# A two-layer streaming encoder on one core: the attention steps get packed second-half transposes, a values product in quarters, and another place for their transposes, taps and channel sums

## The chip, the cores and the metric

One Trainium2 chip, one core. The metric is device time in microseconds (us) of one execution. TensorE does the matrix products (its weight loads are shown apart), VectorE and ScalarE the work on vectors, GpSimd and SyncE only move data here.

## The reference, cut to what matters

```
for each of 2 layers:
    xn = rmsnorm(x); proj = xn @ w_in            # q, k, v, short conv, Conformer GLU, three gates
    s  = q . k over a band of keys;  p = softmax(s, with one sink per head);  o = p @ v
    y_attn = o @ w_attn_out
    y_sc   = (b * conv3(c * h)) @ w_sc_out
    y_cf   = silu(layernorm(conv31(a * sigmoid(g)))) @ w_cf_out
    x += (g_attn*y_attn + g_sc*y_sc + g_cf*y_cf) @ w_o
    x += conv_ffn(rmsnorm(x))                     # up, conv3, silu*gate, down
```

592 tokens (16 meta, 512 prompt, 64 sample), 1024 channels, 16 query heads on 2 key heads of width 64. A chunk of 64 queries sees up to 192 keys; there are 10 chunks, and two key heads, so 20 attention items for each layer.

## The kernel before

Channels lie on partitions. Every large product is made of **panels**: 128 output channels, 8 **units** of 6 matmuls (`unit`, line 384) that take weights split into a high and a low part (`w_hi` made by ScalarE in `high`, line 579; `w_lo` by VectorE in `low`, line 832). A panel's weights are split while the panel before it runs: ScalarE waits until the panel two back is finished, converts, and VectorE subtracts after it. There are 174 panels a layer, in a fixed order.

Attention runs inside the 17 panels that begin with the Conformer's projection `N_CF`. A counter `u` runs over their units (8 to a panel). `divmod(u - SHADE, SLOT)`, with SHADE 8 and SLOT 6, gives the **step** i and the place k in it: at each place every engine adds its piece of attention ahead of that unit. All three queues are strictly in the order of the code. Item i of the step goes through:

- TensorE `scores` (line 428, k=0), into banks 4 and 5, which exist once;
- VectorE `maxima` (lines 944 to 953, k=0): maximum of the scores and the sink;
- ScalarE `exps` (lines 656, 662, k=3): exponentials of 4 head groups, with their sums;
- VectorE `divided` (lines 958 to 963, k=5): sums, reciprocal, multiplication;
- one step later TensorE `turn_first` (line 442, k=1), 4 transposes of the first 128 keys into bank 6, ScalarE `copy_first` (line 672, k=2), then for chunks of more than 128 keys (items 4 to 19) TensorE `turn_rest` (line 453, k=3), 4 transposes of the rest (16 or 64 keys) into the same bank, ScalarE `copy_rest` (line 681, k=4, behind `exps` of the next item);
- TensorE `values` (line 468, k=5): probabilities times values into bank 7, in two column halves of the array;
- two steps later ScalarE `outputs_hi` (line 689, k=0) and VectorE `outputs_lo` (line 972, k=1), which empty bank 7.

VectorE also makes the **taps** of the 31-wide convolution in this stretch (line 1012, 2 instructions each, from u=33 on at every fourth unit), and at a panel's start `low` and, after every second panel, `glu` (line 993). ScalarE makes `high` and, after every second panel, `gate` (line 606), which needs another function table than `exps`, so a table load stands before each of the two.

Further on, in the panels `N_OS`, the layer norm over channels is done: VectorE adds the tiles (`tile_sum`, line 1085), TensorE sums over partitions with a matrix of ones (`channel_sum`, line 396, for "mean" and "var"), ScalarE and VectorE carry on by a table `plan` indexed by the panel.

Of the kernel before, what the change touches and what calls it, by code (L numbers as in the profile page):

```python
# [55 lines left out]
O_SQ, O_SS = 3488, 4732  # L56
O_P, O_PT1, O_PT2, O_SG = 3488, 5024, 6048, 7072
O_CT, O_CH, O_CV, O_BT = 0, 1184, 2376, 3564
# [9 lines left out]
SHADE, SLOT = 8, 6  # L68
TAPS_STEP = 4


def tile_uses():

    count, uses = [0] * 4, {}

    def take(key, s):
        uses[key] = (s, count[s])
        count[s] += 1
    for l in range(DEPTH):
        take((l, N_K), 0)  # L80
        take((l, "n1"), 2)
        take((l, N_V), 1)
        for m in range(KT):
            take((l, N_Q + m), m % 2)
        for m in range(KT):
            take((l, N_CF + 2 * m), 0)
            take((l, N_CF + 2 * m + 1), 1)
        for m in range(KT):
            take((l, N_OA + 2 * m), m % 2)
            take((l, N_OA + 2 * m + 1), 2 + m % 2)  # L90
        for m in range(KT):
            take((l, N_SC + 3 * m), m % 2)
            take((l, N_SC + 3 * m + 1), 2)
            take((l, N_SC + 3 * m + 2), 3)
        a = 0
        for m in range(KT):
            take((l, N_OS + 2 * m), a % 2)
            a += 1
            if m in (1, 4):
                take((l, "mean" if m == 1 else "var"), a % 2)  # L100
                a += 1
            take((l, N_OS + 2 * m + 1), 2 + m % 2)
        for m in range(KT):
            take((l, N_OC + 2 * m), m % 2)
            take((l, N_OC + 2 * m + 1), 2 + m % 2)
        for m in range(KT):
            take((l, N_WO + m), 2 + m % 2)
        take((l, "n2"), 0)
        for t0, n, p0 in PARTS:
            for m in range(n):  # L110
                take((l, p0 + 2 * m), (m + 1) % 2)
                take((l, p0 + 2 * m + 1), 2 + m % 2)
            for m in range(KT):
                take((l, p0 + 2 * n + m), 2 + m % 2)
    take((DEPTH, "n1"), 2)
    return uses
# [46 lines left out]
def encoder(nc, weights, xt, vecs, consts, kcache, vcache, cfhist, spill, y, kp, vp, scp, cfp, ffp, ks, vs):  # L163
# [75 lines left out]
    q_cos, q_sin, q_rot = sem("q_cos"), sem("q_sin"), sem("q_rot")  # L239
    vt_ps, vv_done = sem("vt_ps"), sem("vv_done")  # L240
    s_done, mx_done, nm_done, ds_done = sem("s_done"), sem("mx_done"), sem("nm_done"), sem("ds_done")
# [78 lines left out]
    def _(pool):  # L320
# [10 lines left out]
        for l in range(DEPTH):  # L331
# [10 lines left out]
            pool.dma_start(VV[:, 7, 0, :], vcache[l, :, :]).then_inc(cache_in, 16)  # L342

            pool.wait_ge(kd_in, (l + 1) * 128)
            pool.wait_ge(cache_in, (l + 1) * 32)
# [28 lines left out]
    def _(pe):  # L374
# [56 lines left out]

        def turn_first(l, i):
            g, v, n1 = l * ITEMS + i, i % N_KV, keys_of(i)[0]
            pe.wait_ge(pn_done, g + 1)
            if g:
                pe.wait_ge(pt1_done, g)
            if rests(l, i):
                pe.wait_ge(pt2_done, rests(l, i))
            for x in range(4):
                e, i2 = divmod(x, 2)  # L440
                p = O_P + 768 * v + 192 * x
                last = nc.tensor.transpose(PS[0:n1, 6, 256 * i2 + 128 * e:256 * i2 + 128 * e + 128], scr[:, p:p + n1], ident)  # L442
            last.then_inc(t1_done, 1)

        def turn_rest(l, i):
            g, v, n2 = l * ITEMS + i, i % N_KV, keys_of(i)[1]
            if not n2:
                return
            pe.wait_ge(pt1_done, g + 1)
            for x in range(4):  # L450
                e, i2 = divmod(x, 2)
                p = O_P + 768 * v + 192 * x + 128
                last = nc.tensor.transpose(PS[0:n2, 6, 256 * i2 + 128 * e:256 * i2 + 128 * e + 128], scr[:, p:p + n2], ident)  # L453
            last.then_inc(t2_done, 1)

        def values(l, i):
            c, v = divmod(i, N_KV)
            g, (n1, n2), vt = l * ITEMS + i, keys_of(i), v_tile(c)
            pe.wait_ge(pt1_done, g + 1)
            if n2:  # L460
                pe.wait_ge(pt2_done, rests(l, i) + 1)
            if g:
                pe.wait_ge(ol_done, g)
            for j, (nn, o) in enumerate(((n1, O_PT1), (n2, O_PT2))):
                if nn:
                    for i2 in range(2):
                        p = o + 512 * v + 256 * i2
                        last = nc.tensor.matmul(PS[64 * i2:64 * i2 + 64, 7, 0:256], VV[0:nn, vt, j, 64 * v:64 * v + 64],  # L468
                                                scr[0:nn, p:p + 256], start=(j == 0), stop=(j == 1 or not n2))
            last.then_inc(o_done, 1)  # L470

        def attention_at(l, u):
            i, k = divmod(u - SHADE, SLOT)
            if k == 0 and 0 <= i < ITEMS:
                scores(l, i)
            if 1 <= i <= ITEMS:
                if k == 1:
                    turn_first(l, i - 1)
                if k == 3:
                    turn_rest(l, i - 1)  # L480
                if k == 5:
                    values(l, i - 1)

        for l in range(DEPTH):
# [45 lines left out]
            for m in range(KT):  # L530
                panel(l, N_OS + 2 * m, XN)
                if m == 1:
                    pe.wait_ge(mean_sum, l * 7 + 7)
                    channel_sum((l, "mean"), O_LS, CF_OUT)
                if m == 4:
                    pe.wait_ge(sq_sum, l * 27 + 18)
# [34 lines left out]
    def _(act):  # L571
# [46 lines left out]
        for l in range(DEPTH):  # L618
# [56 lines left out]
            def copy_rest(i):  # L675
                g, v, n2 = l * ITEMS + i, i % N_KV, keys_of(i)[1]
                if not n2:
                    return
                act.wait_ge(t2_done, rests(l, i) + 1)
                act.wait_ge(o_done, g - 1)  # L680
                nc.scalar.activation(scr[0:n2, O_PT2 + 512 * v:O_PT2 + 512 * v + 512], PS[0:n2, 6, :], ACT.Copy) \
                    .then_inc(pt2_done, 1)

            def outputs_hi(i):
# [3 lines left out]
                for e in range(2):  # L688
                    last = nc.scalar.activation(bh[:, 4 * v + e:4 * v + 4:2, q0:q0 + 64],
                                                PS[:, 7, 128 * e:128 * e + 128].rearrange("p (n j) -> p j n", j=2), ACT.Copy)  # L690
                last.then_inc(oh_done, 1)

            def attention_at(u):
# [3 lines left out]
                if k == 2 and 1 <= i <= ITEMS:  # L697
                    copy_first(i - 1)
                if k == 3 and 0 <= i < ITEMS:
                    exps(i)  # L700
                if k == 4 and 1 <= i <= ITEMS:
                    copy_rest(i - 1)

# [46 lines left out]
            def branch_hi(m):  # L750
# [3 lines left out]

            plan = {2: (mean, (0,)), 4: (ln_square, (0, 1)), 5: (ln_square, (2, 3, 4)), 6: (ln_square, (5, 6, 7)),
                    8: (ln_root, (0,)), 11: (silu, (0, 1)), 12: (silu, (2, 3)), 13: (silu, (4, 5, 6, 7))}
            for p in range(2 * KT):
# [64 lines left out]
    def _(dve):  # L822
# [44 lines left out]
        for l in range(DEPTH):  # L867
# [64 lines left out]
            for m in range(KT):  # L932
                low(W + N_Q + m + 2)
                if m == 2:
                    value_tiles(0)
                    value_tiles(1)
                if m:
                    rotation(m - 1)
# [16 lines left out]
            def divided(i):  # L955
                g, v, nk = l * ITEMS + i, i % N_KV, chunk_span(i // N_KV)[2]
                dve.wait_ge(p_done, g + 1)
                V.tensor_tensor(sums[:, v, :], sums[:, v, :], es[:, v, :], ALU.add).then_inc(den_done, 1)
                dve.wait_ge(den_done, g + 1)
                V.reciprocal(rinv[:, v, :], sums[:, v, :]).then_inc(rinv_done, 1)  # L960
                dve.wait_ge(rinv_done, g + 1)
                p = view(O_P + 768 * v, 768).rearrange("p (x n) -> p x n", x=4)[:, :, 0:nk]
                V.tensor_tensor(p, p, rinv[:, v, :].rearrange("p (x o) -> p x o", o=1).to_broadcast([128, 4, nk]), ALU.mult) \
                    .then_inc(pn_done, 1)

            def outputs_lo(i):
# [3 lines left out]
                for e in range(2):  # L970
                    t = slice(4 * v + e, 4 * v + 4, 2)
                    last = V.tensor_tensor(bl[:, t, q0:q0 + 64],
                                           PS[:, 7, 128 * e:128 * e + 128].rearrange("p (n j) -> p j n", j=2),
                                           f(bh[:, t, q0:q0 + 64]), ALU.subtract)
                last.then_inc(ol_done, 1)

            def attention_at(u):
                i, k = divmod(u - SHADE, SLOT)
                if k == 0 and 0 <= i < ITEMS:
                    maxima(i)  # L980
                if k == 1 and 2 <= i < ITEMS + 2:
                    outputs_lo(i - 2)
# [33 lines left out]
            for u in range(2 * KT * KT + KT):  # L1016
# [5 lines left out]
                attention_at(u)  # L1022
                if u > 4 * KT and u % TAPS_STEP == 2:
                    taps(1)

# [73 lines left out]
            def ln_scale(m):  # L1099
                V.tensor_tensor(acc[:, m, :], acc[:, m, :], view(O_LR, CF_OUT), ALU.mult).then_inc(ln_mul, 1)  # L1100

            plan = {0: (tile_sum, (1, 2, 3, 4, 5)), 1: (tile_sum, (6, 7)), 3: (ln_center, (0, 1, 2, 3)),
                    4: (ln_center, (4, 5, 6, 7)), 5: (ln_add, (0, 1, 2)), 6: (ln_add, (3, 4, 5)), 7: (ln_add, (6, 7)),
                    9: (ln_rsqrt, (0,)), 10: (ln_scale, (0, 1, 2, 3)), 11: (ln_scale, (4, 5, 6, 7))}
            for p in range(2 * KT):
# [239 lines left out]
```

## Time and profile before

| | |
|---|---|
| time, median of 3 runs | 2525.44 us (2523.45 to 2526.25) |
| the profiled execution's own time | 2528.57 us |
| its span, first to last instruction | 2527.3 us |
| TensorE busy | 2425.9 us, 96% |
| VectorE, ScalarE busy | 1612.9 us (64%), 898.9 us (36%) |
| mean granted TensorE clock | 0.982 of full |

The profiled execution stands 3.1 us above the median and 1.3 us above its own span; 128.5 to 296.54 us is the first layer from step 4's scores to the end of the last values product. A TensorE that is busy all the time is not one at its full rate: matmuls overlap, and the clock has two levels.

### The profile page before, as it was taken

What the parts mean: (1) busy time and instruction counts of PE and PEld (TensorE: products, weight loads), DVE (VectorE), ACT (ScalarE), POOL (GpSimd) and SP (SyncE); (2) the same over time, 40 slices, a digit from 0 to 9 for tenths busy, and PEclk for the clock granted to TensorE, in tenths of its full rate; (3) what the DMA queues carried; (4) which work ended last, traced back from release to release, by engine and by line L of the source; (5) the groups of instructions that cost most, each with busy time, mean ns of one, the idle gap of its engine ahead of it and who ended that gap; (6) DMA issues with size and microseconds to landing.
All of it is one profiled execution on the core that took longest, in us unless ns stands there. A gap on an engine that the chain in (4) does not pass through costs nothing.

```text
span 2527.3 us, 41322 instructions
## 1 busy us (share of the span) xinstructions
PE 2425.9 (96%) x17474; PEld 2355.8 (93%) x17474; DVE 1612.9 (64%) x2327; ACT 898.9 (36%) x1704; POOL 38.9 (2%) x69
## 2 busy tenths in 40 slices
PE   6998999999999999999999889999999999999997
PEld 6976899998999999999988778999899999999997
DVE  6565699885534663645765566988854356546367
ACT  4354422223523432423434453222234234324243
POOL 2000000000000000000010000000000000000000
PEclk9998999999999999999999899999999999999999
DMA  5211122222232222222241112222222322222222
GB/s 192 85 43 34 55 84 82 78 84 67 89 105 89 83 77 84 82 78 84 94 131 63 43 43 63 76 83 82 78 69 92 108 81 84 79 81 84 77 82 90
DMA packets 58057, 205.79 MB, mean 81 GB/s; under 512 B 8430, under 2 KB 8494, under 8 KB 57614
## 3 DMA queue, kind: packets, MB, share of 16 engines
q1 hardware_dynamic: 54704, 191.56, 22.9%
q0 software_dynamic: 3168, 11.58, 1.5%
q8 instruction: 138, 2.26, 0.4%
q14 instruction: 47, 0.39, 0.0%
HBM read 192.09 MB, written 8.50 MB: 79 GB/s over the span
## 4 chain that ended last, share of the span: by engine, by line
PE 91%; DVE 4%; issue 2%; ACT 1%; DMA 1%; SPq 1%; DVEq 0%; ACTq 0%
PE ps L384 86%; PE ps L468 2%; PE ps L428 1%; DVE cf_acc L1012 1%; PE ps L442 1%; DVE w_lo L832 1%; PE ps L453 1%; PE ps L396 0%; DMA scratch<-scratch 0%; DVE xn_hi_lo L880 0%; ACT w_hi L579 0%; DVE scratch L1085 0%; DMA x_q_merged<-in_xt 0%; DVE scratch L876 0%; DVE x_q_merged L1204 0%
## 5 line engine op out<-in xcount | busy, mean ns | idle before, releaser
L384 PE MATMUL ps<-xn_hi_lo,w_hi 128*128 128x304 f32 (+1 forms) x7552 | 1368.2, 304 | 22.7 <-DVE w_lo L832 11.1
L384 PEld LDWEIGHTS ps<-xn_hi_lo,w_hi 128*128 128x128 f32 x7552 | 1127.9, 190 | 52.7 <-issue 36.3
L384 PE MATMUL ps<-xn_hi_lo,w_lo 128*128 128x304 f32 x3776 | 825.0, 300 | 0.0
L832 DVE TENSOR_TENSOR w_lo<-raw,w_hi 128x1024 fp32r<-128x1024 f32 x348 | 426.1, 1224 | 571.5 <-ACT w_hi L579 570.7
L579 ACT ACTIVATE w_hi<-raw 128x1024 fp32r<-128x1024 f32 x348 | 369.1, 1061 | 1162.3 <-PE ps L384 1161.6
L384 PEld LDWEIGHTS ps<-xn_hi_lo,w_lo 128*128 128x128 f32 x3776 | 612.4, 190 | 0.0
L384 PE MATMUL ps<-branch_hi_lo,w_hi 128*128 128x304 f32 (+1 forms) x2944 | 524.7, 300 | 3.8 <-DVE branch_hi_lo L1159 1.6
L384 PEld LDWEIGHTS ps<-branch_hi_lo,w_hi 128*128 128x128 f32 x2944 | 437.5, 188 | 7.1 <-issue 2.8
L1012 DVE SCALAR_TENSOR_TENSOR cf_acc<-glu,vec,cf_acc 128x622 f32<-128x622 f32 x480 | 383.9, 861 | 0.0
L384 PE MATMUL ps<-branch_hi_lo,w_lo 128*128 128x304 f32 x1472 | 319.2, 298 | 0.0
L384 PEld LDWEIGHTS ps<-branch_hi_lo,w_lo 128*128 128x128 f32 x1472 | 236.5, 189 | 0.0
L1163 DVE SCALAR_TENSOR_TENSOR scratch<-scratch,vec 128x594 f32<-128x594 f32 x176 | 147.2, 836 | 18.7 <-ACT scratch L789 12.1
L1141 DVE TENSOR_TENSOR x_q_merged<-x_q_merged,ps 128x592 f32<-128x592 f32 x64 | 49.3, 771 | 165.4 <-PE ps L384 165.1
L789 ACT ACTIVATE scratch<-scratch,vec 128x594 f32<-128x594 f32 x88 | 69.9, 794 | 154.7 <-DVE scratch L1169 154.7
L384 PE MATMUL ps<-merged_hi_lo,w_hi 128*128 128x304 f32 (+1 forms) x512 | 90.8, 299 | 0.3
L384 PEld LDWEIGHTS ps<-merged_hi_lo,w_hi 128*128 128x128 f32 x512 | 75.8, 188 | 0.7 <-issue 0.7
L944 DVE TENSOR_REDUCE score_max<-ps 128x4 f32<-128x768 f32 (+3 forms) x40 | 32.6, 816 | 63.9 <-PE ps L428 63.8
L1169 DVE TENSOR_TENSOR scratch<-scratch,ps 128x528 f32<-128x528 f32 (+1 forms) x176 | 72.9, 456 | 0.0
L468 PE MATMUL ps<-scratch 128*64 128x256 f32 (+3 forms) x288 | 47.8, 425 | 25.7 <-issue 25.7
L662 ACT ACTIVATE scratch<-ps,neg_max 128x192 f32<-128x192 f32 (+3 forms) x160 | 59.9, 387 | 0.0
L468 PEld LDWEIGHTS ps<-scratch 128*64 128x64 f32 (+3 forms) x288 | 15.4, 139 | 47.2 <-issue 47.2
L384 PE MATMUL ps<-merged_hi_lo,w_lo 128*128 128x304 f32 (+1 forms) x256 | 55.5, 298 | 0.0
(117 smaller groups left out, 1319.9 us busy)
## 6 DMA issues: line engine op xcount, KB each, us to landing
raw<-in_weights SPq DMA_DIRECT2D x348, 512.0 KB, 3.5
spill<-x_q_merged POOLq DMA_DIRECT2D x2, 2368.0 KB, 9.6
x_q_merged<-spill POOLq DMA_DIRECT2D x16, 296.0 KB, 3.2
x_q_merged<-in_xt SPq DMA_DIRECT2D x4, 592.0 KB, 8.7
out_y<-x_q_merged SPq DMA_DIRECT2D x8, 296.0 KB, 2.2
scratch<-scratch SPq DMA_DIRECT2D x72, 18.5 KB
scratch<-scratch SPq DMA_DIRECT2D x8, 132.0 KB, 2.3
con<-in_consts SPq DMA_DIRECT2D x1, 592.0 KB, 11.9
```

The lines of the kernel that those rows point to most:

```text
L384: last = nc.tensor.matmul(to[:, t0:t1], a[:, w % 2, wk], both[:, part, k, t0:t1], start=(k == 0 and j == 0), stop=(k == nk - 1 and j == 2))
L428: last = nc.tensor.matmul(scores_ps(nk)[:, e, i2, :], QI[h, 2 * v + i2, 2 * q0:2 * q0 + 128], KD[h, v, k0:k0 + nk], start=True, stop=True)
L468: last = nc.tensor.matmul(PS[64 * i2:64 * i2 + 64, 7, 0:256], VV[0:nn, vt, j, 64 * v:64 * v + 64], scr[0:nn, p:p + 256], start=(j == 0), s ...
L579: nc.scalar.activation(wh[:, w % 2, :], raw[:, w % 2, :], ACT.Copy).then_inc(hi_done, 1)
L662: last = nc.scalar.activation(scr[:, O_P + 768 * v + 192 * x:O_P + 768 * v + 192 * x + nk], scores_ps(nk)[:, x // 2, x % 2, :], ACT.Exp, b ...
L789: nc.scalar.activation(dst, src[:, 0:S_OUT], ACT.Identity, bias=0.0, scale=col(l, "ffw", m * 3)) \
L832: V.tensor_tensor(wl[:, w % 2, :], raw[:, w % 2, :], f(wh[:, w % 2, :]), ALU.subtract).then_inc(lo_done, 1)
L944: V.tensor_reduce(mx[:, v, :], scores_ps(nk), AX.X, ALU.max).then_inc(mx_done, 1)
L1012: V.scalar_tensor_tensor(acc[:, t, :], src, col(l, "cfw", t * CF_K + k), acc[:, t, :], ALU.mult, ALU.add).then_inc(tap[g], 1)
L1141: V.tensor_tensor(X[:, m, :], X[:, m, :], ps((l, n0 + m)), ALU.add).then_inc(out[USES[(l, n0 + m)][0]], 1)
L1163: V.scalar_tensor_tensor(dst, src[:, k:k + S_OUT], col(l, "ffw", m * 3 + k), dst, ALU.mult, ALU.add) \
L1169: last = V.tensor_tensor(dst[:, o:o + w_], view(O_RF + t0_, w_), ps(key)[:, t0_:t0_ + w_], ALU.mult)
```

## The change

The second part of the keys (`O_PR`) gets a place of its own, in which VectorE writes the two heads of a pair side by side (64 keys each), zeroed once a layer; so 2 transposes of 128x128 replace 4 of 128x64, and go to bank 7, columns 256 to 511. The values product is done in pieces of 128 columns: heads e=0 to bank 7, e=1 to bank 6; of the rests each piece sits in one quarter of the array, for which GpSimd copies the second values to partitions 64 to 127 (`v_twice`). Bank 6 and 7 now hold outputs and transposes, and all transposes of an item stand at k=2 and wait for `ol_done` of the item before. ScalarE's `copy_rest` stands right behind `copy_first`. The taps stand at k=1, ahead of `outputs_lo`, and in odd steps also at k=2 (26 taps, as before). The channel sums of mean and variance stand one tile m (two panels) later, and their plans with them.

```
+            pool.wait_ge(vv_done, 2 * l + 2)
+            pool.dma_start(VV[64:80, 0, 1, :], VV[0:16, 0, 1, :]).then_inc(v_twice, 16)
+            pool.dma_start(VV[64:128, 1:8, 1, :], VV[0:64, 1:8, 1, :]).then_inc(v_twice, 16)
...
-        def turn_first(l, i):
+        def turn(l, i):
             pe.wait_ge(pn_done, g + 1)
             if g:
-                pe.wait_ge(pt1_done, g)
-            if rests(l, i):
-                pe.wait_ge(pt2_done, rests(l, i))
+                pe.wait_ge(ol_done, g)
             for x in range(4):
...
-        def turn_rest(l, i):
...
+            if n2:
+                for i2 in range(2):
+                    p = O_PR + 256 * v + 128 * i2
+                    last = nc.tensor.transpose(PS[:, 7, 256 + 128 * i2:384 + 128 * i2], scr[:, p:p + 128], ident)
+                last.then_inc(t2_done, 1)
...
         def values(l, i):
-            if g:
-                pe.wait_ge(ol_done, g)
-            for j, (nn, o) in enumerate(((n1, O_PT1), (n2, O_PT2))):
...
+            for e in range(2):
+                for i2 in range(2):
+                    p = O_PT1 + 512 * v + 256 * i2 + 128 * e
+                    last = nc.tensor.matmul(PS[64 * i2:64 * i2 + 64, 7 - e, 0:128], VV[0:n1, vt, 0, 64 * v:64 * v + 64],
+                                            scr[0:n1, p:p + 128], start=True, stop=not n2)
+            for e, i2 in ((0, 0), (1, 1), (0, 1), (1, 0)) if n2 else ():
+                r, p = slice(64 * e, 64 * e + n2), O_PT2 + 256 * v + 128 * i2
+                last = nc.tensor.matmul(PS[64 * i2:64 * i2 + 64, 7 - e, 0:128], VV[r, vt, 1, 64 * v:64 * v + 64],
+                                        scr[r, p:p + 128], start=False, stop=True)
...
-                if k == 1:
-                    turn_first(l, i - 1)
-                if k == 3:
-                    turn_rest(l, i - 1)
+            if k == 2 and 1 <= i <= ITEMS:
+                turn(l, i - 1)
...
# ScalarE
                 if k == 2 and 1 <= i <= ITEMS:
                     copy_first(i - 1)
+                    copy_rest(i - 1)
                 if k == 3 and 0 <= i < ITEMS:
                     exps(i)
-                if k == 4 and 1 <= i <= ITEMS:
-                    copy_rest(i - 1)
...
# VectorE
+                if u > 4 * KT and (k == 1 or (k == 2 and i % 2)):
+                    taps(1)
                 if k == 1 and 2 <= i < ITEMS + 2:
                     outputs_lo(i - 2)
...
-                if u > 4 * KT and u % TAPS_STEP == 2:
-                    taps(1)
...
-                if m == 1:
+                if m == 2:
                     pe.wait_ge(mean_sum, l * 7 + 7)
```

VectorE's queue in step 14 of the first layer, before (L944 to L953 `maxima`, L972 `outputs_lo`, L1012 a tap, L832 `low`, L993 `glu`, L958 the start of `divided`):

```order
L944 TENSOR_REDUCE score_max<-ps 128x4 [waits s_done]
L950 SCALAR_TENSOR_TENSOR neg_max<-score_max,neg_sink 128x4 [waits p_done,mx_done]
L953 TENSOR_TENSOR sink_diff<-neg_max,neg_sink 128x4 [waits nm_done]
L972 TENSOR_TENSOR branch_hi_lo<-ps,branch_hi_lo 128x2x64 [waits oh_done]
L972 TENSOR_TENSOR branch_hi_lo<-ps,branch_hi_lo 128x2x64
L1012 SCALAR_TENSOR_TENSOR cf_acc<-glu,vec,cf_acc 128x622 [waits tap0] x2
L832 TENSOR_TENSOR w_lo<-raw,w_hi 128x1024 [waits hi_done,panel_done]
L993 TENSOR_TENSOR glu<-scratch,ps 128x528 [waits panel_done,tile_out0]
L993 TENSOR_TENSOR glu<-scratch,ps 128x64
L958 TENSOR_TENSOR exp_sums<-exp_sums,sink_exp 128x4 [waits p_done]
```

The same step in the changed kernel, whose line numbers differ (L938 to L947 `maxima`, L1016 a tap, L974 `outputs_lo`, L825 `low`, L997 `glu`, L954 to L964 `divided`):

```order
L938 TENSOR_REDUCE score_max<-ps 128x4 [waits s_done]
L944 SCALAR_TENSOR_TENSOR neg_max<-score_max,neg_sink 128x4 [waits p_done,mx_done]
L947 TENSOR_TENSOR sink_diff<-neg_max,neg_sink 128x4 [waits nm_done]
L1016 SCALAR_TENSOR_TENSOR cf_acc<-glu,vec,cf_acc 128x622 [waits tap0] x2
L974 TENSOR_TENSOR branch_hi_lo<-ps,branch_hi_lo 128x2x64 [waits oh_done]
L974 TENSOR_TENSOR branch_hi_lo<-ps,branch_hi_lo 128x2x64
L825 TENSOR_TENSOR w_lo<-raw,w_hi 128x1024 [waits hi_done,panel_done]
L997 TENSOR_TENSOR glu<-scratch,ps 128x528 [waits panel_done,tile_out0]
L997 TENSOR_TENSOR glu<-scratch,ps 128x64
L954 TENSOR_TENSOR exp_sums<-exp_sums,sink_exp 128x4 [waits p_done]
L961 TENSOR_TENSOR scratch<-scratch,inv_den 128x4x128 [waits rinv_done]
L964 TENSOR_TENSOR scratch<-scratch,inv_den 128x2x64 x2
```

The tap has moved from behind `outputs_lo` to ahead of it, and the multiplication of `divided` has become three. TensorE's queue in the same step before, its units (L384) left out (one of them after L428, two after L442, two after L453; L468 is `values`):

```order
L428 MATMUL ps<-scratch,x_q_merged 128x192 [waits p_done]
L428 MATMUL ps<-scratch,x_q_merged 128x192 x3
...
L442 MATMUL ps<-con,scratch 128x128 [waits pt2_done,pt1_done,pn_done]
L442 MATMUL ps<-con,scratch 128x128 x3
...
L453 MATMUL ps<-con,scratch 64x128 [waits pt1_done]
L453 MATMUL ps<-con,scratch 64x128 x3
...
L468 MATMUL ps<-scratch 64x256 [waits ol_done,pt2_done,pt1_done]
L468 MATMUL ps<-scratch 64x256 x3
```

And in the changed kernel (two units after L430, the scores; three after the transposes L443 and L448; L462 and L466 are `values`):

```order
L430 MATMUL ps<-scratch,x_q_merged 128x192 [waits p_done]
L430 MATMUL ps<-scratch,x_q_merged 128x192 x3
...
L443 MATMUL ps<-con,scratch 128x128 [waits ol_done,pn_done]
L443 MATMUL ps<-con,scratch 128x128 x3
L448 MATMUL ps<-con,scratch 128x128 x2
...
L462 MATMUL ps<-scratch 64x128 [waits pt2_done,pt1_done]
L462 MATMUL ps<-scratch 64x128 x3
L466 MATMUL ps<-scratch 64x128 x4
```

The wait for `ol_done` has moved from `values`, five units behind the scores, to the transposes, two units behind them.

## Rows read from the trace of the kernel before

**Rows 1.** TensorE's waits from 128.5 to 296.6 us: total, times, longest.

```profile
PE ps L468 <- issue: 12.9, 10, 2.8
PE ps L453 <- ACT scratch L672: 7.3, 4, 2.8
```

**Rows 2.** Stretches: length, each engine's busy time (instructions), granted clock, DMA.

```profile
128.50:296.54 168.04, 147.78 (x999) 121.50 (x998) 106.35 (x209) 84.95 (x242) 1.77 (x2) 0.93 0.13 42
...
128.50:135.52 7.02, 7.02 (x54) 6.13 (x53) 5.20 (x13) 4.08 (x15) 0.00 (x0) 1.00 0.25 75
157.10:165.28 8.18, 8.18 (x61) 6.83 (x61) 6.60 (x13) 2.76 (x11) 0.00 (x0) 1.00 0.16 59
```

**Rows 3.** All engines in order of time, steps 10 to 13 of the first layer.

```profile
209.13 0.60 PE L442 MATMUL ps<-con,scratch 128*128 128x128 f32 x4
...
209.77 0.60 ACT L672 ACTIVATE scratch<-ps 128x512 f32<-128x512 f32 x1 [0.92 <-PE ps L442]
...
213.58 0.59 ACT L681 ACTIVATE scratch<-ps 64x512 f32<-64x512 f32 x1
...
214.27 1.23 PE L468 MATMUL ps<-scratch 128*64 128x256 f32 x8 [0.85 <-issue]
```

**Rows 4.** TensorE in order of time, step 7 of the first layer.

```profile
157.10 0.92 PE L428 MATMUL ps<-scratch,x_q_merged 64*128 64x192 f32 x8
157.95 0.81 PE L384 MATMUL ps<-xn_hi_lo,w_hi 128*128 128x304 f32 x4
...
158.88 0.60 PE L442 MATMUL ps<-con,scratch 128*128 128x128 f32 x4
159.23 0.79 PE L384 MATMUL ps<-xn_hi_lo,w_hi 128*128 128x304 f32 x4
...
160.12 0.70 PE L384 MATMUL ps<-xn_hi_lo,w_hi 128*128 128x304 f32 x4
...
160.94 0.60 PE L453 MATMUL ps<-con,scratch 128*64 128x128 f32 x4
```

**Rows 5.** TensorE after a long wait, steps 10 and 11.

```profile
193.22 1.69 PE L468 MATMUL ps<-scratch 128*64 128x256 f32 x8 [2.84 <-issue]
...
196.62 1.65 PE L428 MATMUL ps<-scratch,x_q_merged 64*128 64x192 f32 x8
```

**Rows 6.** The two channel sums of the first layer's norm, each with the panel behind it.

```profile
573.70:589.20 15.50, 9.45 (x54) 8.73 (x55) 6.92 (x9) 2.41 (x4) 0.00 (x0) 0.78 0.21 68
621.80:629.40 7.60, 7.60 (x55) 7.31 (x54) 1.23 (x1) 3.86 (x5) 0.00 (x0) 1.00 0.21 71
```

**Rows 7.** TensorE and VectorE, step 13 of the first layer.

```profile
217.30 0.81 PE L384 MATMUL ps<-xn_hi_lo,w_hi 128*128 128x304 f32 x4
217.41 0.96 DVE L944 TENSOR_REDUCE score_max<-ps 128x4 f32<-128x768 f32 x1 [2.31 <-PE ps L428]
...
218.69 1.63 DVE L1012 SCALAR_TENSOR_TENSOR cf_acc<-glu,vec,cf_acc 128x622 f32<-128x622 f32 x2
...
220.24 0.48 DVE L972 TENSOR_TENSOR branch_hi_lo<-ps,branch_hi_lo 128x128 fp32r<-128x128 f32 x2
```

**Rows 8.** The panel start in step 8, as before.

```profile
166.13 0.81 PE L384 MATMUL ps<-xn_hi_lo,w_hi 128*128 128x304 f32 x4
...
167.69 0.95 DVE L944 TENSOR_REDUCE score_max<-ps 128x4 f32<-128x768 f32 x1
```

**Rows 9.** ScalarE and VectorE around the panel start in step 6.

```profile
150.91 0.20 ACT L656 ACTIVATE sink_exp<-sink_diff 128x4 f32<-128x4 f32 x1
...
153.29 1.06 ACT L579 ACTIVATE w_hi<-raw 128x1024 fp32r<-128x1024 f32 x1 [0.58 <-PE ps L384]
...
155.59 0.83 DVE L993 TENSOR_TENSOR glu<-scratch,ps 128x528 f32<-128x528 f32 x2
156.34 0.15 DVE L958 TENSOR_TENSOR exp_sums<-exp_sums,sink_exp 128x4 f32<-128x4 f32 x1
...
156.74 0.96 DVE L963 TENSOR_TENSOR scratch<-scratch,inv_den 128x768 f32<-128x768 f32 x1
```

## What the change should do to the time, and why

> **What bounds the kernel now.** TensorE is busy for 96% of the span, so only its waits, its own work and its clock count. The waits view says where it waits: in the attention stretch of a layer 14 times, 20.2 us together, ahead of the values product (L468) and of the second transposes (L453) [rows 1]. Order of time shows why: ScalarE's copy of the rests ends at 213.58 + 0.59 = 214.17, the product starts 0.1 later, after 0.85 us of idling [rows 3]. The copies are late because the exponentials, a panel's `high` and a gate with its table load stand ahead of them in ScalarE's queue.
>
> The stretch from step 4 to the last product takes 168.0 us [rows 2]. Without waits it would be: step 4 7.0; the 14 steps 5 to 18 at 8.18, the length of step 7, where TensorE never idles [rows 2], 114.5; step 19 8.18 and after it five units (a unit is 160.94 - 160.12 = 0.82 [rows 4]), two sets of transposes (0.47 each) and a product (1.4), together 14.6. That makes 136.1. Of the remaining 31.9, 20.2 are the waits; I put the last 11.7 down to the clock, whose mean is 0.93 in the stretch and 1.00 in step 7 [rows 2]: after a wait of 2.84 the product takes 1.69 in place of 1.23 and the scores behind it 1.65 in place of 0.92 [rows 3 to 5], the 1.2 GHz level. The stretch has four waits of 2.8 (two for each of the two lines [rows 1]), so each costs 2.9 us more in slow work.
>
> A second place: the channel sum of the mean and the panel behind it take 15.5 us, that of the variance with its panel 7.6 [rows 6]. The mean waits for VectorE and then runs slow: 7.9 us a layer.
>
> **The change part by part**, each for one layer.
>
> *Transposes.* Four take 158.88 to 159.23 from the first start to the next unit, 0.117 apiece [rows 4]. Two of 128 columns replace four in 16 items: 16 x 0.23 = 3.7 us saved.
>
> *Values.* The first half keeps its columns (256 for each column half of the array, now in pieces of 128). In the second half two passes of 256 columns become two of 128, if the four quarters run side by side; at 0.9 ns a column (0.117 / 128) that is 0.23, less some for more weight loads: I take 0.2, bounds 0 and 0.3. 16 x 0.2 = 3.2. The Trainium skill (TensorEngine Tiling, Key Properties) says that tiles load and multiply independently but that changing the tiling mode drains the engine. The steps before and after change mode equally often, so the drain stays; by its "up to 2x" on the whole second half the term would be 0.3, 1.6 us a layer more.
>
> Work left over: 136.1 - 3.7 - 3.2 = 129.2.
>
> *Mean and variance later.* The mean is asked for two panels (13 us, a panel being 8 units) after where it waited 7.9, and its last additions move by one panel only; nothing in VectorE's queue grows there. The LN plan moves as a whole by two panels; its last SiLUs then stand in the final panel, ahead of the conversions for the first Conformer output panel, which TensorE reaches a gate panel (6.5) later. Saved: 7.9, bounds 6 and 8.
>
> *Free pieces.* The two GpSimd copies run during the q panels, some 40 us ahead of the first product; if they were late the first product alone would wait. The memset and the split multiplication (0.96 for 768 elements [rows 9], now about 0.65 + 2 x 0.25) lengthen VectorE by 0.2 a step, where it idles for ScalarE anyway.
>
> *The copy of the rests ahead of the exponentials.* It takes away the waits of rows 1 as they stand: the products then find their copies 1.5 us early. The 20.2 us go.
>
> *The transposes' new wait.* They need `ol_done` of the item before, since its outputs now lie in bank 6. Take scores ending at s (the next unit's start). TensorE is ready for the transposes at s + 0.93 (157.95 to 158.88 [rows 4]) + 0.82 = s + 1.75. VectorE in the new order does reduction and two small operations, then a tap, then `outputs_lo`. Before, odd steps with a tap at k=0 had just this order: 217.30 is s, the reduction starts at 217.41, the tap at 218.69, the outputs run from 220.24 to 220.72 [rows 7], which is s + 3.42. With 0.07 for the signal the transposes start at s + 3.49 and TensorE idles **1.75 us in a plain step**. What stands behind this wait: six transposes, two copies, the exponentials, the sums; with it the step is 8.18 - 0.43 + 1.75 = 9.5 long.
>
> Panel starts make it longer, since `low` is in VectorE's queue and waits for `high`:
> - Start at k=0 (steps 8, 16): the reduction comes at 167.69 - 166.13 = s + 1.56 [rows 8] in place of 0.11, so 1.45 more: 3.2. With a `glu` as well (0.75 (155.59 to 156.34 [rows 9])): 3.95 in step 12; 3.7 in step 4, whose reduction is shorter by 0.2. In step 20 there are no scores: 2.3 from `high` to `glu` [rows 9], 0.75, tap 1.55, outputs 0.48, against two units: 3.5.
> - Start at k=4 (steps 6, 10, 14, 18): the exponentials now wait for the transposes. Copies start at s + 3.49 + 0.64 (209.13 to 209.77 [rows 3]) = 4.15, take 0.55 + 0.35, the exponentials 1.8 (from 150.91 to 0.58 ahead of 153.29 [rows 9]): 6.85. Only then `high`; 2.3 later (9.15) `glu` or the division; with `glu` 9.9, plus 1.4 for the division (156.34 to 157.70, and the split [rows 9]): 11.3, without 10.55. The next reduction is due at 9.5 + 0.1. So steps 7 and 15 wait 1.7 more (3.5), steps 11 and 19 0.95 more (2.7).
> - Start at k=2 (5, 9, 13, 17): `high` and gate pass while TensorE waits; nothing added.
>
> Sum of 17 waits: eight plain (5, 6, 9, 10, 13, 14, 17, 18) 14.0; 8 and 16 6.4; 4, 12, 20 11.2; 7 and 15 7.0; 11 and 19 5.4: **44.0**, against 20.2.
>
> *Clock.* Before, waits of 2.8 dropped it each time. Nine of the new waits are 2.7 or longer (4, 7, 8, 11, 12, 15, 16, 19, 20), four pairs of them next to each other, so that the second finds TensorE partly slow already (it then arrives later and waits less). I count eight at 2.9: 23. Bounds: 11.7 as before; all 17 at 2.9, 49.
>
> **Sum** for a layer: 129.2 + 44.0 + 23 = 196.2 against 168.0: +28.2; mean -7.9: +20.3. Two layers: +40.6. The profiled execution's 2528.57 becomes 2569; it stood 3.1 above the median, so the timed median becomes 2525.4 + 40.6 = **2566 us**.
>
> **Rivals.**
> 1. *The clock does not drop more than before* (a wait broken by transposes or met at another phase leaves it up): 11.7 in place of 23. For it: drops so far come after long waits alone. Against: more waits are long. 2566 - 22.6 = 2543. Chance 0.17.
> 2. *The clock drops after nearly every wait.* For it: 1.75 in each step is much idling in one place, where before most steps had under 1. Against: before, steps with shorter waits ran on at full clock, as step 13 [rows 3, 7]. 49 in place of 23: 2566 + 52 = 2618. Chance 0.14.
> 3. *Faster: the waits stay plain.* If VectorE caught up behind each panel start, all 17 waits would be 1.75 (29.8), none long enough to slow the clock: 129.2 + 29.8 = 159.0, 9.0 less than before, and 7.9 of the mean: 2525 - 34 = 2491. The point where it turns: waits and clock together under 168.0 - 129.2 + 7.9 = 46.7 a layer. Against it: the reduction at s + 1.56 is in the trace [rows 8]. Chance 0.08.
> 4. *The change does what it sets out to do*, with transposes not held at all, because outputs are done before TensorE comes: waits and slow clock vanish, 168.0 - 129.2 + 7.9 = 46.7 a layer, 2432. Against: s + 3.42 is later than s + 1.75, and VectorE's queue can't be passed. Chance 0.02.
> 5. *The quarters don't run side by side*: 6.4 us more, 2572, within the forecast.
>
> **How the numbers follow.** The forecast (with 5) has 0.56, and about 0.03 is left for cases between 3 and the forecast that come out level. About 0.2% (5 us) is what a measurement of this kernel can tell. Slower: 0.56 + 0.17 + 0.14 = 0.87, less 0.01 for the edge of rival 1; faster 0.10; same 0.04. Forecast's own range: waits 44 by 15% (13 us on two layers) and one or two drops either way (12): 2548 to 2586. For 8 in 10 the range takes in rival 1 with its 2543 and part of rival 2, whose drops are all at full price only at its end: 2538 to 2606.
>
> **What the profile after would show.** Right: the wait ahead of the transposes (`turn`) as TensorE's largest, 80 to 90 us over both layers, released by VectorE's `outputs_lo`; plain steps near 9.5 us with one gap of 1.75 two units after the scores; no wait at the values product; scores of 1.6 in more steps; no wait at the mean's sum, and that panel 7.6 long. The attention stretch near 196 us. Wrong: transposes starting less than 2 us after the scores' end, or a stretch under 176 us; a new wait at the values product or at the scores would mean that I misjudged ScalarE's queue; a wait at the first Conformer output panel, that the moved plan costs something.

## The result, and the profile after

The changed kernel takes **2546.97 us** (median of 4 runs, 2542.35 to 2547.95) against 2525.27 (2523.45 to 2526.25) in the same session: ratio **1.0083, interval 1.0066 to 1.0101**, slower by 21.7 us. The forecast was 2566 within 2538 to 2606, slower at 0.86: sign and range hold, the size is about half.

First the page of the changed kernel: span, then busy time and share of each engine.

```profile
span 2546.7 us, 41837 instructions
...
PE 2417.9 (95%) x17698; PEld 2365.5 (93%) x17698; DVE 1617.2 (64%) x2393; ACT 890.9 (35%) x1704; POOL 41.5 (2%) x73
```

TensorE is busy for 8.0 us less than before, in a span that is 19.4 us longer, so it stands still more. TensorE's waits over the whole span (what is waited for: total, times, longest):

```profile
PE ps L443 <- DVE branch_hi_lo L974: 80.6, 34, 3.8
...
PE ps L398 <- DVE scratch L833: 5.2, 2, 2.8
```

One line answers to both of [rows 1]: the transposes (L443) wait for `outputs_lo` (L974), 17 times a layer. Nothing waits at the values product (L462, L466). At the channel sums (L398) only the other norm's wait (L833) is left. The same view of the first layer's stretch alone:

```profile
PE ps L443 <- DVE branch_hi_lo L974: 40.8, 17, 3.8
```

Next, stretches of the changed kernel: length, busy time (instructions) of PE, PEld, DVE, ACT, POOL, granted clock, DMA. The first two are the attention stretch (step 4's scores to the end of the last product) of the first and the second layer, the third is the channel sum of the first layer's mean with the panel behind it:

```profile
129.98:314.87 184.89, 143.99 (x1100) 125.25 (x1099) 109.07 (x242) 81.20 (x242) 1.77 (x2) 0.93 0.13 39
1384.21:1572.73 188.52, 148.59 (x1100) 130.13 (x1099) 109.08 (x242) 81.44 (x242) 1.78 (x2) 0.90 0.12 38
...
604.36:611.96 7.60, 7.60 (x54) 7.31 (x53) 1.23 (x1) 2.28 (x3) 0.00 (x0) 1.00 0.21 71
```

The same stretches before took 168.04 [rows 2] and, in the second layer:

```profile
1377.00:1545.03 168.03, 147.94 (x1000) 121.48 (x999) 106.44 (x209) 84.94 (x242) 1.77 (x2) 0.93 0.13 42
```

So the account of the two profiled executions is: +16.9 and +20.5 in the two stretches, and the spans differ by 19.4, so everything else gives back 17.9. The mean's panel shows most of that: 15.50 [rows 6] became 7.60.

A plain step (10, first layer) of the changed kernel, all engines in order of time (start, duration, engine, operation, idle time before and who ended it):

```profile
196.25 0.81 PE L386 MATMUL ps<-xn_hi_lo,w_hi 128*128 128x304 f32 x4
196.37 0.96 DVE L938 TENSOR_REDUCE score_max<-ps 128x4 f32<-128x768 f32 x1 [1.40 <-PE ps L430]
...
197.64 1.64 DVE L1016 SCALAR_TENSOR_TENSOR cf_acc<-glu,vec,cf_acc 128x622 f32<-128x622 f32 x2
197.73 0.44 PE L386 MATMUL ps<-xn_hi_lo,w_lo 128*128 128x304 f32 x2
...
199.19 0.48 DVE L974 TENSOR_TENSOR branch_hi_lo<-ps,branch_hi_lo 128x128 fp32r<-128x128 f32 x2
...
199.82 0.63 PE L443 MATMUL ps<-con,scratch 128*128 128x128 f32 x4 [1.66 <-DVE branch_hi_lo L974]
...
203.05 0.66 PE L462 MATMUL ps<-scratch 128*64 128x128 f32 x8
203.63 0.21 PEld L466 LDWEIGHTS ps<-scratch 64*64 64x64 f32 x8 [0.17 <-issue]
203.63 0.45 PE L466 MATMUL ps<-scratch 64*64 64x128 f32 x8
204.01 0.81 PE L386 MATMUL ps<-xn_hi_lo,w_hi 128*128 128x304 f32 x4
```

Scores end at s = 196.25. TensorE's two units run out, while VectorE does the reduction, the tap and only then the outputs, which end at 199.67, s + 3.42. The product takes 203.05 to 204.01. The wait column says 1.66, but it counts from the modelled end of the last matmul (197.73 + 0.44 = 198.17); the next instruction would have started at s + 1.75 = 198.00, so a step loses 0.17 more than that column says.

A panel start at k=0 (step 8), VectorE's queue:

```profile
175.96 1.23 DVE L825 TENSOR_TENSOR w_lo<-raw,w_hi 128x1024 fp32r<-128x1024 f32 x1 [3.22 <-ACT w_hi L574]
177.11 0.95 DVE L938 TENSOR_REDUCE score_max<-ps 128x4 f32<-128x768 f32 x1
...
179.92 0.48 DVE L974 TENSOR_TENSOR branch_hi_lo<-ps,branch_hi_lo 128x128 fp32r<-128x128 f32 x2
```

The `low` ahead of it moves the reduction to 177.11; with s = 175.54 (the unit behind the scores) that is s + 1.57, as in [rows 8], and the wait is 3.10.

### The profile page after: what moved, and what is told of

The parts are those of the page before. It is cut to its first block, busy times and chain, and to the rows that moved or that the text cites. A ratio compares the mean times of both kernels' runs of the same rounds, so it can differ in the third digit from the quotient of the medians.

```text
span 2546.7 us, 41837 instructions
## 1 busy us (share of the span) xinstructions
PE 2417.9 (95%) x17698; PEld 2365.5 (93%) x17698; DVE 1617.2 (64%) x2393; ACT 890.9 (35%) x1704; POOL 41.5 (2%) x73
## 4 chain that ended last, share of the span: by engine, by line
PE 87%; DVE 7%; ACT 3%; issue 2%; DMA 1%; SPq 0%; DVEq 0%; ACTq 0%
PE ps L386 84%; DVE cf_acc L1016 2%; DVE score_max L938 1%; ACT w_hi L574 1%; PE ps L443 1%; PE ps L462 1%; DVE w_lo L825 1%; ACT scratch L657 1%; PE ps L430 1%; DVE branch_hi_lo L974 0%; DVE xn_hi_lo L873 0%; PE ps L398 0%; DVE glu L997 0%; DMA x_q_merged<-in_xt 0%; PE ps L466 0%
## 5 line engine op out<-in xcount | busy, mean ns | idle before, releaser
L386 PE MATMUL ps<-xn_hi_lo,w_hi 128*128 128x304 f32 (+1 forms) x7552 | 1375.2, 305 | 21.1 <-DVE w_lo L825 11.2
L825 DVE TENSOR_TENSOR w_lo<-raw,w_hi 128x1024 fp32r<-128x1024 f32 x348 | 426.1, 1224 | 560.6 <-ACT w_hi L574 560.5
L1016 DVE SCALAR_TENSOR_TENSOR cf_acc<-glu,vec,cf_acc 128x622 f32<-128x622 f32 x480 | 384.0, 860 | 0.0
L443 PE MATMUL ps<-con,scratch 128*128 128x128 f32 (+2 forms) x160 | 27.0, 295 | 80.6 <-DVE branch_hi_lo L974 80.6
L443 PEld LDWEIGHTS ps<-con,scratch 128*128 128x128 f32 (+2 forms) x160 | 17.5, 141 | 88.3 <-issue 87.8
L667 ACT ACTIVATE scratch<-ps 128x512 f32<-128x512 f32 (+2 forms) x40 | 23.9, 596 | 145.8 <-PE ps L443 145.8
```

What stands on the lines that cost most here:

```text
L386: last = nc.tensor.matmul(to[:, t0:t1], a[:, w % 2, wk], both[:, part, k, t0:t1], start=(k == 0 and j == 0), stop=(k == nk - 1 and j == 2))
L825: V.tensor_tensor(wl[:, w % 2, :], raw[:, w % 2, :], f(wh[:, w % 2, :]), ALU.subtract).then_inc(lo_done, 1)
L1016: V.scalar_tensor_tensor(acc[:, t, :], src, col(l, "cfw", t * CF_K + k), acc[:, t, :], ALU.mult, ALU.add).then_inc(tap[g], 1)
```

## The experiments

The theory: `outputs_lo` stands behind a tap and, at panel starts, behind `low` and `glu`, in a queue that is strictly in order; that alone holds the transposes, and the clock adds to the long waits. The rivals are those of the prediction: the clock as the main loss, or as none; and that the new transposes, quarters or other wait sources cost it. All ratios are to the kernel before.

**The tap behind `outputs_lo` again.** One swap in the changed kernel:

```diff
-                if u > 4 * KT and (k == 1 or (k == 2 and i % 2)):
-                    taps(1)
                 if k == 1 and 2 <= i < ITEMS + 2:
                     outputs_lo(i - 2)
+                if u > 4 * KT and (k == 1 or (k == 2 and i % 2)):
+                    taps(1)
```

> The changed kernel with one order turned round: at k=1 VectorE empties the outputs before it does the tap. Theory (the tap ahead of the outputs holds the transposes): the outputs end 1.55 us earlier, at s + 1.87 in a plain step, TensorE's wait ahead of the transposes shrinks from about 40 us a layer to 18 to 20 (what is left is at panel starts), plain steps go from 9.63 to about 8.1 us, most drops of the clock go; 2475 to 2500 us. Rival (the longer loop through ScalarE and VectorE is the bound, whatever the place of the tap): the wait turns up ahead of the scores or the values product, plain steps stay above 9.3, 2535 to 2547 us.

Measured: **2478.54 us, 0.9821 (0.9806 to 0.9835)**, 68 us below the changed kernel. TensorE's waits in its first-layer stretch:

```profile
PE ps L443 <- DVE branch_hi_lo L974: 15.2, 11, 2.3
PE ps L430 <- ACT scratch L657: 1.8, 2, 1.0
PE ps L462 <- ACT scratch L676: 1.3, 2, 0.8
```

40.8 us of waits became 18.3, with the same instructions on every engine: the place of the tap is the change's whole loss and more. What is left sits at panel starts and just behind them.

**Channel sums alone.** Into the kernel before, only the later mean and variance, with the two tables that hang on them:

```diff
-            if m in (1, 4):
-                take((l, "mean" if m == 1 else "var"), a % 2)
+            if m in (2, 5):
+                take((l, "mean" if m == 2 else "var"), a % 2)
...
-                if m == 1:
+                if m == 2:
...
-                if m == 4:
+                if m == 5:
```

> The kernel before with one part of the change alone: the channel sums of mean and variance, and the plans with them, stand two panels later. Theory: 7.9 us a layer less, 2509 to 2511 us, no wait at the mean's sum. Rival (the wait turns up later in the norm, for instance ahead of the first Conformer output panel): 2520 to 2526 us.

Measured: **2507.18 us, 0.9932 (0.9917 to 0.9946)**, 18.0 less. The attention's waits stay (here of both layers; [rows 1] has the first):

```profile
PE ps L468 <- issue: 26.0, 20, 2.8
PE ps L453 <- ACT scratch L672: 14.5, 8, 2.8
```

and there is none at the mean's sum. The forecast had 15.8 for this part; it is a little more.

**All but the channel sums.** The reverse, put on the changed kernel:

```diff
-                if m == 2:
+                if m == 1:
...
-                if m == 5:
+                if m == 4:
```

> The changed kernel with the channel sums of mean and variance and their plans put back two panels. Theory (the parts add up): 16 to 18 us more than the changed kernel, 2561 to 2566 us, with a wait of 6 us at the mean's sum in each layer. Rival (the slower attention leaves VectorE more time, so the sums would be in time anyway): 2546 to 2550 us.

Measured: **2568.38 us, 1.0168 (1.0152 to 1.0184)**, 21.4 above the changed kernel, just past what was expected. The wait is back:

```profile
PE ps L398 <- DVE scratch L1087: 12.5, 2, 6.4
```

The two parts don't quite add up: +44.4 without the sums (2524.0 was the kernel before beside it) and -18.0 with them alone make +26.4, and +21.7 was measured. The 5 us between these two are placed below.

**The clock by itself.** Where TensorE waits, it is given 10 matmuls with a weight of zeros, which add nothing to a panel that is being summed (in 12 of the 17 steps with waits: steps 5, 9, 13 and 17, whose transposes stand at a panel's start, and step 20 get none; `zero` is made once, by ScalarE):

```diff
         def turn(l, i):
...
+            u = SHADE + SLOT * (i + 1) + 2
+            if i >= 3 and u < 2 * KT * KT and u % KT:
+                for _ in range(10):
+                    nc.tensor.matmul(ps((l, N_CF + u // KT))[:, 0:FRONT], zero[:, :], xh[:, 0, 0:FRONT], start=False, stop=False)
             pe.wait_ge(pn_done, g + 1)
             if g:
                 pe.wait_ge(ol_done, g)
```

> The changed kernel with ten extra matmuls (zero weights, added to the running panel's sum, 1.4 us at full clock) ahead of the transposes' wait in the 12 steps a layer in which a panel is open there; the result stays the same. Theory (the transposes wait for VectorE, and the drops of the clock after the long waits cost 11 to 15 us a layer on top): the wait in the rows falls by 1.4 us in each of these steps, the outputs end at the same s + 3.43, and the slow stretches become fewer: 2520 to 2540 us. Rival (the waits alone make the loss, the clock costs nothing): 2545 to 2549 us. Rival (TensorE's own work is the bound there): 2547 + 2 x 12 x 1.4 = 2580 us.

Measured: **2528.94 us, 1.0016 (1.0006 to 1.0025)**, 18 below the changed kernel although TensorE has more to do. Its plain step 10 and its first-layer stretch:

```profile
194.21 0.96 DVE L945 TENSOR_REDUCE score_max<-ps 128x4 f32<-128x768 f32 x1 [1.40 <-PE ps L432]
...
195.84 1.55 PE L442 MATMUL ps<-xn_hi_lo,zero 128*128 128x304 f32 x10
...
197.66 0.63 PE L449 MATMUL ps<-con,scratch 128*128 128x128 f32 x4 [0.27 <-DVE branch_hi_lo L981]
```

```profile
131.84:308.53 176.69, 151.72 (x1220) 133.35 (x1219) 109.05 (x242) 80.91 (x242) 1.77 (x2) 0.98 0.13 41
```

The transposes start 3.45 behind the reduction, as in the changed kernel (194.21 to 197.66, there 196.37 to 199.82): the same outputs hold them. Yet the stretch is 8.2 shorter and the clock 0.98 in place of 0.93. So the slow clock is a cost of its own, 8 us in this layer and about 9 a layer over both, and filling the wait takes most of it away. Against the swapped tap (2478.54) it still loses 50 us with a clock of 0.990 for 0.991 over the span: that is the wait.

**All waits plain.** VectorE's `low` and `glu` at a panel's start go behind the attention pieces of their step, by a table of places, from the fifth panel start on; the tap stays ahead of the outputs:

```diff
+            late = {0: 1, 2: 0, 4: 3}
...
-                if k == 0 and p:
-                    low(W + N_CF + p + 1)
-                    if p % 2 == 0:
-                        glu(p // 2 - 1)
+                if u % KT == 0 and u and (u <= 4 * KT or late[(u - SHADE) % SLOT] == 0):
+                    panel_start(u // KT)
                 attention_at(u)
+                for d in (1, 3):
+                    if u - d > 4 * KT and (u - d) % KT == 0 and late[(u - d - SHADE) % SLOT] == d:
+                        panel_start((u - d) // KT)
```

> The changed kernel with the same shift of low and glu alone; the tap stays ahead of the outputs. Theory: every wait ahead of the transposes becomes a plain one of 1.7 us (steps 4, 6 and 14 a little more), 80.6 us become 60 to 63, the long waits and with them most drops of the clock go: 2497 to 2520 us, so that the prediction's third rival (all waits plain) is tried by itself. Rival (waits of 1.7 in every step drop the clock as often as long ones): 2525 to 2535 us.

Measured: **2504.74 us, 0.9913 (0.9896 to 0.9929)**, 42 below the changed kernel. The first-layer stretch and its waits:

```profile
126.95:291.21 164.26, 134.18 (x1100) 115.88 (x1099) 109.19 (x242) 81.11 (x242) 1.77 (x2) 0.99 0.13 43
```

```profile
PE ps L443 <- DVE branch_hi_lo L974: 29.9, 17, 3.2
```

This is rival 3 built, nearly: with 0.17 for each wait, which the column doesn't count, the waits are 32.8 where the prediction said 29.8, since steps 4, 6 and 14 still wait 3.15, 1.88 and 2.08. It gives a clean reading of the work: 164.26 - 32.8 = 131.5, of which one slow stretch, of two and a half units behind the wait of step 14, is some 1.6 (0.66 a unit, worked out below): 129.9 against the 129.2 of the prediction. And 12 waits of 1.66 to 1.67 in this layer were not followed by one slow unit (the clock is 0.99), which rules out rival 2 for waits of this length.

**The transposes one place later.** On TensorE only:

```diff
-            if k == 2 and 1 <= i <= ITEMS:
+            if k == 3 and 1 <= i <= ITEMS:
                 turn(l, i - 1)
```

> The changed kernel with the transposes one unit later (k=3 in place of 2), taps as they are. Theory: they start when the outputs are done, as before the edit, but TensorE has done one more unit by then: each of the 17 waits a layer falls by 0.82 us, some drops of the clock go, and the copies (done at s + 5.4) are still ahead of the product (s + 6.0): 2505 to 2520 us. Rival (the loop is the bound): the wait moves to the values product or the scores, 2540 to 2550 us.

Measured: **2523.47 us, 0.9996 (0.9987 to 1.0006)**, 23.5 below the changed kernel, and 3 above what was expected. Waits of its first-layer stretch:

```profile
PE ps L443 <- DVE branch_hi_lo L974: 31.4, 17, 3.1
PE ps L430 <- ACT scratch L657: 2.4, 5, 0.9
```

A unit of cover (0.82) times 17 is 13.9; the wait shrank by 9.4 and scores now wait 2.4, because the exponentials stand behind the copies of transposes that come later, and the banks of the scores exist once. Steps 7 and 15, behind a panel start, wait 3.08 here, against 3.08 and 2.42 in the changed kernel, so the cover gained them nothing. So the place is no substitute for the order: what VectorE finishes late stays late.

**Both orders.** The first swap and the late `low` together:

> The kernel with the outputs ahead of the tap, and VectorE's panel start (low and glu) moved behind the attention pieces of its step: at a start on k=0 behind k=1, at one on k=4 behind k=1 of the next step (from the sixth panel on). Theory (what was left of the wait ahead of the transposes comes from low and glu standing ahead of the reduction or the division): those waits fall from 30.4 to under 10 us over both layers, steps at panel starts get as long as plain ones, hardly a drop of the clock is left: 2443 to 2460 us. Rival (ScalarE's high, gate and table loads hold the steps at panel starts): the wait turns up at the scores or the product, 2470 to 2480 us.

Measured: **2462.39 us, 0.9747 (0.9731 to 0.9763)**, the fastest version, 62 us below the kernel before, 2 above what was expected. Its first-layer stretch:

```profile
132.15:276.94 144.79, 134.21 (x1100) 115.79 (x1099) 107.27 (x240) 80.78 (x242) 0.68 (x1) 0.99 0.15 46
```

The same stretch in the waits view:

```profile
PE ps L443 <- DVE branch_hi_lo L974: 6.3, 6, 2.2
PE ps L430 <- ACT scratch L657: 1.8, 2, 1.0
PE ps L462 <- ACT scratch L676: 1.3, 2, 0.8
```

The rest is partly in no wait line. Its step 10:

```profile
196.22 0.71 PE L386 MATMUL ps<-xn_hi_lo,w_hi 128*128 128x304 f32 x4
...
196.68 0.48 DVE L974 TENSOR_TENSOR branch_hi_lo<-ps,branch_hi_lo 128x128 fp32r<-128x128 f32 x2
...
197.31 0.63 PE L443 MATMUL ps<-con,scratch 128*128 128x128 f32 x4
```

The unit of 196.22 would be followed at 197.04 (0.82), the transposes start at 197.31: 0.27 lost, though no wait is printed. With 129.9 of work, 9.4 of printed waits (6.3 in 6 steps, 1.8 and 1.3), 0.27 in the 11 other steps (3.0), 0.17 in the 6 (1.0) and one slow stretch (1.6), 144.9 comes out against 144.79. The 0.27 holds to 0.01 in ten of the 11 steps; step 5 loses 0.08.

## Why the prediction was right, and where its size was off

**The cause is shown.** The prediction had VectorE do reduction, two small operations, a tap and only then `outputs_lo`, which would be done at s + 3.42: they end there to 0.01 us. The swap of the tap took away more than the loss, the late `low` the extra of panel starts.

**Work left over, 129.2**: holds to 0.7 us, 129.9 by the kernel with plain waits. The values product was to be 0.2 shorter. In the kernel before, its step 7 shows the product and the unit behind it, 1.16 apart:

```profile
163.11 1.23 PE L468 MATMUL ps<-scratch 128*64 128x256 f32 x8
164.27 0.81 PE L384 MATMUL ps<-xn_hi_lo,w_hi 128*128 128x304 f32 x4
```

In the changed kernel it is 0.96 (203.05 to 204.01, above), so 0.20 it is, with the second half in 0.38. The Trainium skill (TensorEngine Tiling (Array Packing), Key Properties) says that tiles of the array compute independently; the trace agrees, since 8 matmuls of 128 columns at 0.117 would take 0.94 one after another. It also says that a change of mode drains the engine; the 0.17 of idling ahead of L466's first load is what this trace shows at such a place.

**Waits, 44.0**: 40.8 and 39.8 in the wait view, and with the 0.17 of each of 17 waits 43.7 and 42.7. By kind, in the first layer and with the 0.17: step 8 3.27 (3.2 forecast), step 12 4.01 (3.95), five of the plain steps 1.83 to 1.84 (1.75). Others came out otherwise, and that the sum fits is in part luck: steps 4, 7, 11, 15 and 19 were shorter, 3.33, 3.25, 2.50, 2.59 and 2.50 (3.7, 3.5, 2.7, 3.5 and 2.7 forecast), steps 6, 14 and 20 longer, 2.07, 2.25 and 3.81 (1.75, 1.75 and 3.5). Behind a panel start (7, 11, 15, 19) VectorE was less late than I worked out.

**Clock, 23**: this is the term that was mis-sized. With 129.9 of work, what is left in the stretches is 184.89 - 129.9 - 43.7 = 11.3 and 188.52 - 129.9 - 42.7 = 15.9, against 23 forecast. The number of drops was about right: units run slow after 7 waits of the first layer and after 9 of the second, where I counted eight. The price was not: 11.3 / 7 = 1.6 and 15.9 / 9 = 1.8 for a drop, not 2.9. I had taken 2.9 as the mean of 11.7 us over four drops before, and those four were not alike (some of the 11.7 may also be idling that the wait column doesn't count). The last one cost no more than the new ones. Behind its product, in the kernel before:

```profile
277.87 1.23 PE L468 MATMUL ps<-scratch 128*64 128x256 f32 x8 [2.83 <-issue]
...
283.33 0.60 PE L442 MATMUL ps<-con,scratch 128*128 128x128 f32 x4
```

That is 5.46 from the product to the next transposes, where step 7 needs 1.16 + 1.01 for the product and its unit and 0.85 + 0.93 for the scores and theirs [rows 2, 4], 3.95 in all: 1.5 lost. Another was no single drop: from 224.54 to 234 TensorE was slow with a product that waited again in its midst, and I read as one drop's price what was a longer stretch. That product, its wait and a slow unit 5.5 us on:

```profile
226.89 2.17 PE L468 MATMUL ps<-scratch 128*64 128x256 f32 x8 [0.71 <-issue]
...
232.34 1.35 PE L384 MATMUL ps<-xn_hi_lo,w_hi 128*128 128x304 f32 x4
```

Now the new ones. TensorE in the changed kernel, behind the wait of step 7, where the clock drops, and then behind that of step 8, where it doesn't:

```profile
167.96 0.63 PE L443 MATMUL ps<-con,scratch 128*128 128x128 f32 x4 [3.08 <-DVE branch_hi_lo L974]
...
168.56 1.23 PE L386 MATMUL ps<-xn_hi_lo,w_hi 128*128 128x304 f32 x4
...
170.09 1.19 PE L386 MATMUL ps<-xn_hi_lo,w_hi 128*128 128x304 f32 x4
...
171.57 0.95 PE L386 MATMUL ps<-xn_hi_lo,w_hi 128*128 128x304 f32 x4
```

```profile
180.55 0.63 PE L443 MATMUL ps<-con,scratch 128*128 128x128 f32 x4 [3.10 <-DVE branch_hi_lo L974]
...
181.16 0.79 PE L386 MATMUL ps<-xn_hi_lo,w_hi 128*128 128x304 f32 x4
```

A slow unit runs from 170.09 to 171.57, 1.48 in place of 0.82, so 0.66 is lost on each; two to three of them make the price of 1.6 to 1.8.

**Mean, 7.9 a layer**: the panel itself lost exactly that (15.50 to 7.60). Outside the two stretches 17.9 was given back in place of 15.8, and the two experiments on the sums gave 18.0 and 21.4. The profiled executions place most of the difference. From the last values product over mean and variance to the next norm's channel sum, the changed kernel and the one with the sums alone are 8.0 (first layer) and 8.3 us (second) shorter than the kernel before, 16.3 together, and the one with all but the sums is 9.2 and 9.1 longer than the changed one, 18.3. What is above that lies in places that these edits don't touch. The first-layer attention stretch with the sums alone (168.04 at a clock of 0.93 before), and then with all but the sums (184.89 at 0.93 in the changed kernel):

```profile
128.48:293.46 164.98, 144.77 (x1000) 119.19 (x999) 106.47 (x209) 85.05 (x242) 1.78 (x2) 0.95 0.13 43
```

```profile
132.10:318.88 186.78, 145.21 (x1100) 126.71 (x1099) 108.96 (x242) 81.11 (x242) 1.77 (x2) 0.92 0.12 39
```

The same goes for the norm that opens the second layer: before, TensorE ran slow behind a wait of 1.84 (1281.82), in the changed kernel at full rate behind one of 2.10 (1292.13). So 2 of the 5 us are at the moved sums themselves (18.3 for 16.3); the other 3, and most of the 2 above 15.8, go with the clock, which drops at other waits from kernel to kernel.

**The sum.** Clock -11.7 and -7.1, work +0.7 in each layer, waits -0.3 and -1.3, the rest -2.1 against the forecast's terms: 40.6 - 21.1 = 19.5, and the profiled executions differ by 19.4. Rival 1 is nearest in time (2543), but its mechanism is not what happened: the first layer's 11.3 is close to its 11.7 by luck, with more drops, 7 and 9 for four, that cost less on the mean. Rivals 3 and 4 failed in the changed kernel for the reason given, and 3 holds in the kernel that was built for it, 14 us above its price of 2491: the waits (3.0 above 29.8), the slow stretch (1.6) and the work (0.7) make 5.3 a layer of it, and the other 3 us are open. Rival 5 is out by the 0.38.

## What to carry to other kernels

When a wait is moved to an earlier place in one engine's queue, ask what stands ahead of its releaser in the other engine's queue: here work that could have stood anywhere (a tap, a weight split) stood ahead of the one operation that TensorE needed, and the same instructions in another order made 1.0083 into 0.9747. Price a wait with the clock it may cost, but take that price from a stretch in which nothing else held the engine. And compare start times with what a full-rate run would have, since idle time after a modelled end is a little short.

## What the hardware showed that was not expected

The length of a wait does not alone decide whether the clock drops. In the changed kernel the units ran slow after 3.08 us (step 7) and at full rate after 3.10 (step 8, both above); in its second layer they ran slow after 1.88, while in the kernel with all waits plain the same 1.88 (step 6 of the first layer) and 12 waits of 1.66 to 1.67 in that layer left them at full rate. The case that ran slow after 1.88, with the slow unit behind it:

```profile
1410.17 0.63 PE L443 MATMUL ps<-con,scratch 128*128 128x128 f32 x4 [1.88 <-DVE branch_hi_lo L974]
1410.77 1.03 PE L386 MATMUL ps<-xn_hi_lo,w_hi 128*128 128x304 f32 x4
```

Ten matmuls on zeros in the wait were enough to keep the clock up (0.98 for 0.93) and gave back 18 us of 2547, though they compute nothing.
